# Norms of q and k computed in the projection stage, and the causal mask cast before the first gathers

## The diff under test

The projection stages square the q and k blocks as they are copied out for the store, sum them per head, and turn the sums into inverse roots once per stage. The three factors (for q, for k, and for k times beta) are stored with the gates, whose rows grow by 48 values. The mix stages scale q, k and kb with them. GpSimd waits for the constants and casts the mask before it issues its first gathers, and PE waits for gates, constants and mask only at the first cumulative sum.

```diff
-               ("edl", H), ("dt", H), ("dtedl", H)):
+               ("edl", H), ("dt", H), ("dtedl", H), ("rq", H), ("rk", H), ("rkb", H)):
...
-                sp.wait_ge(S["g_done"], 1)
+                sp.wait_ge(S["g_norms"], 1)
                 sp.dma_start(io["gates"][tiles[0]:tiles[0] + NT, :, :].rearrange("i p c -> p i c"), out[:]).then_inc(S["g_store"], 16)
...
+                def squared(j):
+
+                    v.wait_ge(S["c_trevac"], NB * (j + 1))
+                    squares.sync()
+                    last = v.tensor_tensor(sq[:, 0:nf, :], tok[:, j % 2, 0:nf, :], tok[:, j % 2, 0:nf, :], ALU.mult)
+                    if packed:
+                        last = v.tensor_tensor(sq[0:PACK, nf, :], tok[0:PACK, j % 2, nf, :], tok[0:PACK, j % 2, nf, :], ALU.mult)
+                    squares.mark(last)
+
+                def summed(j):
+
+                    squares.sync()
+                    halves = lambda ap: ap.rearrange("p i (h d) -> p i h d", d=HD)
+                    last = v.tensor_reduce(out=ssq[:, 0:nf, 2 * j:2 * j + 2], in_=halves(sq[:, 0:nf, :]), axis=AX, op=ALU.add)
+                    if packed:
+                        last = v.tensor_reduce(out=ssq[0:PACK, nf, 2 * j:2 * j + 2], in_=sq[0:PACK, nf, :].rearrange("p (h d) -> p h d", d=HD),
+                                               axis=AX, op=ALU.add)
+                    squares.mark(last)
+
+                def norms():
+
+                    squares.sync()
+                    inverse_root(v, squares, ssq[:], ssx[:], ssw[:], ssq[:], 1.0, L2_EPS)
+                    v.wait_ge(S["g_done"], 1)
+                    v.tensor_scalar(F("rq"), ssq[:, :, 0:H], HD ** -0.5, None, ALU.mult)
+                    v.tensor_copy(F("rk"), ssq[:, :, H:2 * H])
+                    v.tensor_tensor(F("rkb"), ssq[:, :, H:2 * H], F("beta"), ALU.mult).then_inc(S["g_norms"], 1)
+
                 taps = Chain(v, S["c_taps"])
                 v.wait_ge(S["c_cst"], 32 if packed else 16)
                 for j in range(CT):
                     if j >= 2:
                         copy_out(j - 1)
+                    if 1 <= j - 2 < H + 1:
+                        summed(j - 3)
+                    if 0 <= j - 2 < H:
+                        squared(j - 2)
+                    if j == H + 4:
+                        norms()
                     v.wait_ge(S["c_evac"], j + 1)
...
                 c = Chain(g, S["g"])
-                at("start")
                 g.wait_ge(S["consts"], 48 if packed else 32)
                 c.mark(g.tensor_copy(hidden[0:R, 0:R], B["delta"][0:R, 0:R]))
-
+                at("start")
                 at("norm")
...
                 pe.wait_ge(S["qk_in"], 16)
-                pe.wait_ge(S["rows_in"], 16)
-                pe.wait_ge(S["gates_in"], 16)
-                pe.wait_ge(S["consts"], 48 if packed else 32)
-                pe.wait_ge(S["g"], 1)
                 at("norm")
...
+                        if hf == 0 and s == 0:
+
+                            pe.wait_ge(S["gates_in"], 16)
+                            pe.wait_ge(S["consts"], 48 if packed else 32)
+                            pe.wait_ge(S["g"], 1)
                         b = U.open(pe, "CUM", hf, s)
...
+                pe.wait_ge(S["rows_in"], 16)
                 b = U.open(pe, "BCT")
...
                 v.wait_ge(S["qk_in"], 16)
-                c(tt(sq[0:R, :], q, q, ALU.mult))
-                c(v.tensor_reduce(out=B["ss"][0:R, 0:H], in_=heads(sq[0:R, :]), axis=AX, op=ALU.add))
-                c(tt(sq[0:R, :], k, k, ALU.mult))
-                c(v.tensor_reduce(out=B["ss"][0:R, H:2 * H], in_=heads(sq[0:R, :]), axis=AX, op=ALU.add))
+                v.wait_ge(S["gates_in"], 16)
                 at("norm")
-                root_of(B["rs"][0:R, :], B["ss"][0:R, :], 1.0, L2_EPS, 2 * H)
-                c(v.tensor_scalar(B["rs"][0:R, 0:H], B["rs"][0:R, 0:H], HD ** -0.5, None, ALU.mult))
-                tt(heads(q), heads(q), per_head(B["rs"][0:R, 0:H]), ALU.mult)
-                tt(heads(k), heads(k), per_head(B["rs"][0:R, H:2 * H]), ALU.mult).then_inc(S["qk_norm"], 1)
-                v.wait_ge(S["qk_norm"], 1)
-                v.wait_ge(S["gates_in"], 16)
-                tt(heads(kb[0:R]), heads(k), per_head(F("beta")[0:R]), ALU.mult).then_inc(S["kb"], 1)
+                tt(heads(kb[0:R]), heads(k), per_head(F("rkb")[0:R]), ALU.mult).then_inc(S["kb"], 1)
+                v.wait_ge(S["kb"], 1)
+                tt(heads(k), heads(k), per_head(F("rk")[0:R]), ALU.mult)
+                tt(heads(q), heads(q), per_head(F("rq")[0:R]), ALU.mult).then_inc(S["qk_norm"], 1)
                 at("prep")
```

More of the change, by code:

```diff
@@ L166, in project @@
         out = sb("p_out", [P, NT, NG])
+        sq, ssq, ssx, ssw = sb("p_sq", [P, NT, P]), *(sb(f"p_{n}", [P, NT, 2 * H]) for n in ("ssq", "ssx", "ssw"))
         ps = [ctx.enter_context(nc.psum_tensor(f"p_ps{i}", [P, 512], F32, allow_name_mangling=True)) for i in range(6)]
@@ L172, in project @@
                  "z_ws", "z_small", "z_mm", "z_silu", "z_st0", "z_st1", "z_st2",
-                 "g_in", "g_v", "g_mag", "g_e1", "g_p1", "g_ln", "g_decay", "g_sums", "g_last", "g_exp", "g_done", "g_store"] + [
+                 "g_in", "g_v", "g_mag", "g_e1", "g_p1", "g_ln", "g_decay", "g_sums", "g_last", "g_exp", "g_done", "g_store", "g_sq", "g_norms"] + [
                  f"w_in{i}" for i in range(NWR)]
@@ L560, in copy_out @@
                         last.then_inc(S["c_trevac"], 1)
+                squares = Chain(v, S["g_sq"])
+                squares.mark(v.memset(ssq[:], 1.0))
+                def squared(j):
[20 more added lines that the diff above has]
+                    v.tensor_tensor(F("rkb"), ssq[:, :, H:2 * H], F("beta"), ALU.mult).then_inc(S["g_norms"], 1)
                 taps = Chain(v, S["c_taps"])
@@ L936, in allocate_mix @@
             ("delta", [P, 512], F32), ("bct", [P, 4, P], F32), ("cb", [P, 2, P], F32),
-            ("ss", [P, 2 * H], F32), ("rs", [P, 2 * H], F32), ("root_x", [P, 2 * H], F32), ("root_w", [P, 2 * H], F32),
+            ("ss", [P, H], F32), ("rs", [P, H], F32), ("root_x", [P, H], F32), ("root_w", [P, H], F32),
             ("ssy", [P, 2], F32), ("stats", [P, 2, 6], F32), ("mv", [P, 4], F32),
```

## What the kernel has to compute

```python
qkv, dn_conv_new = causal_conv(dn_qkv, dn_conv_prev, dn_conv_w)
qkv = jax.nn.silu(qkv)
q, k, v = jnp.split(qkv, [DN_QK_DIM, 2 * DN_QK_DIM], axis=-1)
q = l2_normalize(q.reshape(bsz, length, DN_HEADS, DN_HEAD_K)) * (DN_HEAD_K ** -0.5)
k = l2_normalize(k.reshape(bsz, length, DN_HEADS, DN_HEAD_K))
...
beta = jax.nn.sigmoid(dn_b.astype(jnp.float32))
...
act = jax.nn.gelu(jnp.einsum('thkd,td->thk', u_tab[idx], xb).astype(jnp.float32), approximate=False)
return jnp.einsum('thk,thkd->td', (gate * act).astype(xb.dtype), v_tab[idx])
```

## Baseline

| | |
|---|---|
| median of 3 runs | 5416.39 us |
| the profiled execution's time | 5418.9 us |
| its span | 5417.1 us |
| PE busy | 3477.0 us (64%) |
| DVE busy | 3348.6 us (62%) |
| GpSimd (POOL) busy | 2685.9 us (50%) |
| ScalarE (ACT) busy | 715.8 us (13%) |
| granted TensorE clock, mean | 0.798 of full speed |
| DMA, mean | 276 GB/s |
| tile 6: loads issued from | 3520.85 us |
| tile 6: first gather issued | 3521.58 us |

### Profiler output for the unedited kernel

One profiled execution on the slowest core, in us unless ns is written; L12 is line 12 of the kernel. 1 busy time (PEld: TensorE's weight loads), 2 busy tenths in 40 slices (PEclk: granted clock), 3 DMA queues, 4 the chain that ended last, 5 costly groups with the idle time before them and its releaser, 6 DMA issues. The chain is left out here.

```text
span 5417.1 us, 52659 instructions
## 1 busy us (share of the span) xinstructions
PE 3477.0 (64%) x17388; PEld 1929.2 (36%) x17388; DVE 3348.6 (62%) x7219; ACT 715.8 (13%) x2591; POOL 2685.9 (50%) x2288
## 2 busy tenths in 40 slices
PE   6878366588786476566488878566667646556206
PEld 5565352244452452352133345154145212211001
DVE  4235996478444895676557633598478667784470
ACT  1131210111210210210021121021020010000000
POOL 1000475464334665675454423367577565426685
PEclk9988678799988678778599998777877765577658
DMA  4353578898658789889888746688899986759668
GB/s 168 133 179 113 187 235 326 298 372 304 256 202 311 277 283 378 331 313 351 302 325 290 283 185 233 252 314 317 344 355 325 347 314 221 279 210 363 254 219 305
DMA packets 467260, 1497.00 MB, mean 276 GB/s; under 512 B 60096, under 2 KB 122240, under 8 KB 454416
## 3 DMA queue, kind: packets, MB, share of 16 engines
q0 software_dynamic: 324864, 1141.04, 57.7%
q1 hardware_dynamic: 120912, 330.01, 16.4%
q10 hardware_dynamic: 21216, 22.60, 1.3%
HBM read 1480.07 MB, written 55.29 MB: 283 GB/s over the span
## 5 line engine op out<-in xcount | busy, mean ns | idle before, releaser
L2025 POOL DMA_INDIRECT e_ring<-peer_u,e_idx x1152 | 1453.9, 1262 | 1179.0 <-issue 496.2
L2025 POOL DMA_INDIRECT e_ring<-peer_v,e_idxT x1104 | 1182.6, 1071 | 1132.9 <-PE e_ff L2177 579.6
L2061 DVE CUSTOM_DVE_ANT_0 e_ring<-e_ring,e_x 128x1024 f32<-128x1024 f32 (+1 forms) x1152 | 1377.9, 1231 | 289.8 <-DMA e_ring<-peer_u,e_idx 281.1
L2177 PE MATMUL e_ff<-e_ring,e_strips 128*32 128x512 f32 x4416 | 758.0, 786 | 622.4 <-DMA e_ring<-peer_v,e_idxT 475.0
L349 PE MATMUL p_ps<-p_hT,p_w 128*128 128x256 f32 (+2 forms) x1728 | 570.8, 485 | 0.0
L2177 PEld LDWEIGHTS e_ff<-e_ring,e_strips 128*32 128x32 f32 x4416 | 166.8, 130 | 1105.6 <-issue 1103.6
L349 PEld LDWEIGHTS p_ps<-p_hT,p_w 128*128 128x128 f32 x1728 | 329.7, 196 | 206.9 <-issue 127.4
L1312 PE MATMUL bank<-wbuf,kqb 128*128 128x512 f32 (+1 forms) x544 | 282.7, 676 | 103.7 <-DMA wbuf<-w_out 103.5
L1398 PE MATMUL bank<-wbuf,kqb 128*128 128x512 f32 (+1 forms) x576 | 269.0, 615 | 21.6 <-DMA wbuf<-wc 20.5
L373 PE MATMUL p_ps<-p_w,p_hT 128*128 128x512 f32 (+1 forms) x576 | 252.6, 601 | 0.0
L1814 DVE MAX8 top<-kb_kdec 128x8 f32<-128x128 f32 (+1 forms) x144 | 40.3, 280 | 332.5 <-ACT kb_kdec L1539 303.1
(11 more groups left out here) (334 smaller groups left out, 4531.6 us busy)
## 6 DMA issues: line engine op xcount, KB each, us to landing
p_w<-w_in SPq DMA_DIRECT2D x156, 512.0 KB, 3.3
wbuf<-w_out SPq DMA_DIRECT2D x72, 1024.0 KB
wbuf<-wc SPq DMA_DIRECT2D x72, 1024.0 KB
e_ring<-peer_u,e_idx POOLq DMA_INDIRECT x1152
e_ring<-peer_v,e_idxT POOLq DMA_INDIRECT x1104
rows<-p_tok SPq DMA_DIRECT2D x72, 192.0 KB
rows<-rows SPq DMA_DIRECT2D x8, 1280.0 KB
z<-p_zs SPq DMA_DIRECT2D x32, 256.0 KB
```

The costliest lines, as they stand in the source:

```text
L2025: g.indirect_dma_start(out=self.ring[:, i % RING, :], out_offset=None, in_=table[:, :], in_offset=at, bounds_check=NEXP - 1, oob_is_err=Fa ...
L2061: v.tensor_tensor_reduce(out=self.ring[0:U, i, :], in0=self.ring[0:U, i, :], in1=self.x[0:U, :], scale=1.0, scalar=0.0, op0=ALU.mult, op1= ...
L2177: last = nc.tensor.matmul(self.ff[i][32 * j:32 * j + 32, :], self.strips[:, self.strip_of[t] % NSTRIP, j, 31 - s:63 - s], self.ring[:, sel ...
```

## On the chip

Change in run time: +0.72%.

The kernel became slower: 5451.69 us, the median of ten runs (5436.45 to 5466.59), against 5410.54 us for the kernel before in the same rounds (5393.7 to 5429.5). The ratio is 1.0072 with a 95% interval of 1.0054 to 1.009, by which some 39 us were lost. The profiled execution after has a span of 5471.7 us, about 20 us above its median, so that stage times taken from it are read beside those of other runs. Between the two profiled spans lie 54.6 us.

A forecast was written before the change was run, and what follows sets the result against it. It took the full DMA engines and landed gathers to bound the tile heads. Gains of 8 us (tile 0) and 9 us (three tiles with leftover rows), less 6 us in the projections, gave 11 us gained: 5405 us, range 5365 to 5432.

The forecast's parts named there:

- reordering doesn't shrink that sum, so L1593 starts again near 3546 us: Token tile heads: 9.5 MB in 26 us must move in any order, so the first causal products gain 0.
- 8 us for tile 0: Head of tile 0, which has no gathers: taking the norms off DVE gains 8 us.
- almost nothing elsewhere: Other heads: 0 in three tiles without leftover rows, about 3 us each with them, 0 in two without dot products.
- The 3 us each in the tiles with leftover rows: Heads of the three tiles that first finish a previous tile's rows: about 3 us gained each, 9 in all.
- The prediction gave 6 us: Projections: slack covers nearly all squares and sums; the root chain, once per stage, doesn't fit and costs 6 us for three stages.
- The 1.46 us of slack: Projections: 1.46 us between the convolution's end and its silu covers nearly all of 0.8 to 1.3 us added per block.
- The slower way: Tiles with dot products: late first gathers shift the whole gather stream and outweigh the gains, about 5435 us; slower: chance 0.23.
- the small price: In the slower case, 3 us lost in each of two tiles, against 5 us in each of six.

## Review

### Why the prediction was wrong

It forecast 11 us gained, 5405 us, with a range of 5365 to 5432 us; the kernel took 5451.69 us, a ratio of 1.0072, some 39 us slower.

**The main cause is GpSimd's new order, the wait for the constants and the cast ahead of the first gathers.** That edit alone, in the kernel before, costs a ratio of 1.0062 (1.0038 to 1.0085), about 34 us. Taking it back in the changed kernel brings 1.0072 down to 1.0012 (0.9989 to 1.0035). In tile 6 the first gather went out 9.6 us after the tile's first load and not 0.7 us. A smaller cost comes from the norms: moved with both the old GpSimd order and PE's old waits, they gave 1.0042 (1.002 to 1.0064). Whether PE's later waits give some of that back was not decided.

**The step that failed: "reordering doesn't shrink that sum, so L1593 starts again near 3546 us".** (L1593 is the line of the first causal products.) The prediction saw that the DMA engines were full (94% busy), that the first causal products wait for seven gathered rows, and that the gathers would start 9 us later. It took the 9.5 MB moved in 26 us for all of the tile's own loads, put at 5.9 MB, and just seven gathers, and concluded that in any order the products would come at the same time. The bytes moved were indeed the same, 9.07 and 9.04 MB in 25 us. But the own loads are 6.27 MB, and not all of them lie ahead of the seventh row: before, when the products began, 5.42 MB of them had landed beside 4.17 MB of gathered rows, and the rest, z, h or weights for later, came until 30 us after the first load. After, they had all landed at 21.2 us, with only 1.62 MB of gathered rows beside them; of 9 MB in 25 us, 3.90 were gathered rows before and 2.74 after. In place of 25.3 us the causal products came at 28.4 us in this tile, and at 32.7 and 33.7 us, for 26.1 and 25.2, in the two tiles where PE first needs four v rows. With z, h and the first weights held back in the changed kernel, the causal products of the three tiles without leftover rows came at 26.0, 25.4 and 24.8 us and not at 29.6, 29.0 and 28.4. The Trainium skill's page "DMA: Bandwidth & Descriptors", section "Queues, rings and completion order", says that each DMA engine takes turns, packet by packet, among the queues that have work for it. By that rule a queue that joins late gets a share from then on and no priority for what it missed. The trace agrees: from 3568 to 3576 us, with both queues at work, the gathers moved 1.54 MB and the own loads 1.81 MB.

**How large it is, and where.** (A head is the time from a tile's first load to its first causal product.) In the two pairs of kernels that differ only in this order, the late gathers lengthen the heads by 26.6 us (changed kernel) and 25.0 us (kernel before) over eight tiles. Of that, tiles 2 and 5 have 15 and 14.6 us, tiles 1, 3 and 6 about 10, tiles 4, 7 and the last 1.4 and 0.6. By the stages of the same traces (one execution each) tiles 4, 7 and the last still took 7.2 and 6.8 us more each on average. That points to a loss behind the heads, but single stages scatter by several us (tile 3 took 400.5 us for 405.1 with its head 3.9 us longer), and which wait carries it wasn't isolated.

**The gain that wasn't one.** 7.9 us less of DVE's work in each of nine tiles was put at 8 us for tile 0 and almost nothing elsewhere, and that holds. Tile 0, which has no gathers, had its first causal product at 31.7 us instead of 39.7 and took 303.1 us instead of 312.3. Elsewhere, with the gathers first again, the heads were 24.8 to 26.6 us against 24.8 to 26.1 us before in the tiles without leftover rows: DVE was ready 8 us sooner and waited for rows. The trace before already had the sign of it: after its norms DVE took six rows without a gap and then waited 0.58 us for the seventh, so the landed rows and not its own work set the product. The 3 us each in the tiles with leftover rows did not come: 33.6 and 33.5 us for 33.8 and 33.4, and 36.2 for 34.4 in the last.

**The projections were mis-sized.** The prediction gave 6 us. The norms made there, with the mix stages left alone, cost a ratio of 1.0022 (0.9999 to 1.0044), 12 us; the convolution blocks took 13.4 us more. The 1.46 us of slack was read in the first stage and largely covers the work there: 0.60 us of it remained, and the stage's blocks took 1.5 us more. It was carried over to the second and third, where DVE also has expert work between the convolutions; those took 4.0 and 7.9 us more. Two things make up 6.6 of the 7.9. In a block where DVE also had an expert's layer norm, PE waited 4.71 us for the silu and not 1.67. The root chain, once per stage, lengthened a wait only from 1.57 to 2.11 us. At both places the granted clock then was at half speed, for 6.8 and 3.4 us, and PE's matmuls took 8.8 and 8.1 us for 6.4. The sum had no term for the clock.

**The slower way was named, with the smallest chance.** A late start that shifts the gather stream was priced at 5435 us, and "slower" had a chance of 0.23. Its mechanism is the right one; the time was 17 us above it. It gave 5 us to each of six tiles and 3 to each of two; the heads of tiles 1, 3 and 6 lost 2.9 to 3.9 us against the kernel with the gathers first again, and tiles 2 and 5, which got the small price, 6 and 9. Its own terms, 36 us lost on the 5405, add up to 5441 and not 5435 us.

### What to carry to other kernels

When the DMA engines are full at the head of a stage, ask not how many bytes are moved there but which of them are issued first. Here the transfers that the first product waits for had to go out before any wait, also before a 0.3 us cast that another engine needs. Before work is taken off an engine, ask what it waits for next; here 7.9 us became a wait for rows. Slack for added work has to be read in each stage, not in the emptiest one, and a longer wait of PE can cost more than its length: look at the granted clock behind it.

### What the runs showed that was not expected

- Shorter heads aren't a shorter kernel. Holding back 3.7 MB of early loads cut the heads of tiles 1, 3 and 6 by 3.6 us each and still gave 1.0098 (1.0063 to 1.0133), against 1.0072 without. The held bytes have to be moved later, and in tile 2 the engines ran dry for some 3 us in between; that this is what took the gain isn't shown.
- With gathers first, the same hold cut eight heads by 22 us in all (the sum of 230.1 us fell to 208.5) and gave 0.999 (0.997 to 1.001), no sure difference from before.
- PE paid for a small wait mostly in clock. A 4.06 us chain on DVE, once per stage, lengthened one wait of PE from 1.57 to 2.11 us in the third projection stage. In the 9.2 us from the end of that wait the granted clock was 0.81, where the waits of 1.57 us before left it at 1.00, and sixteen matmuls took 8.09 us for 6.39. The three blocks lost 2.2 us, 0.54 by the wait and 1.70 by the clock.
